# The second layer's input projection inside the first layer's tail block, in two halves of the tokens

### What is the reference?

```python
mod = jnp.dot(jax.nn.silu(c), ada_w) + ada_b
sh1, sc1, g1, sh2, sc2, g2 = jnp.split(mod[:, None, :], 6, axis=-1)
h = rmsnorm(x, norms[0]) * (1 + sc1) + sh1
aq, ak, av, af, bq, bk, bv, bg, ca, cb = split_cols(jnp.dot(h, w_in))
logf = jax.nn.log_sigmoid((af + b_f).astype(F32))
...
q_b = rope(bq.reshape(n, L, HB, DKB), pos)
k_b = rope(bk.reshape(n, L, HB, DKB), pos) * (DKB ** -0.5)
...
u = ca * jax.nn.sigmoid(cb)
cv, conv_state = causal_dwconv(conv_ctx, u, conv_w, conv_b)
...
mix = jnp.dot(jnp.concatenate([o_a, o_b, o_c], axis=-1), w_o)
x = x + g1 * rmsnorm(mix, norms[1])
h2 = rmsnorm(x, norms[2]) * (1 + sc2) + sh2
up, ffn_state = causal_dwconv(ffn_ctx, jnp.dot(h2, ffn_up), ffn_conv_w, ffn_conv_b)
a, b = jnp.split(up, 2, axis=-1)
f = jnp.dot(jax.nn.silu(a) * b, ffn_down)
x = x + g2 * rmsnorm(f, norms[3])
```

### Which lines change?

The second layer no longer has a project block. Its 11 weight tiles go twice through the tail's ring of three weight buffers, first for the 512 columns of the first half (as soon as the last down-projection tile has run), then for the 520 columns of the second half. The second half's last norm is computed on VectorE and ScalarE while TensorE works on the first half. In the first pass VectorE makes the low parts of the weight tiles, in the second GpSimd. VectorE applies 32 taps of the second layer's convolution there, and the mixer of that layer applies 30, three per pass. All 24 pairs of modulation tiles of the second layer are computed within the second half of the first layer's MLP, where 8 were before. The first layer's project block is as it was, but for its name's argument. Buffers that both blocks need now lie in one place (`k_box`), and the entry's input rows lie in `cat`. The semaphores and buffers that the new code uses, the second pass of the samples, and the reading of results on ScalarE are left out of the diff below.

```diff
-TAPS_EARLY = 50
+TAPS_EARLY = (50, 32)
...
+        TAPS, TAPS_STEP = 2 * CONV_W - TAPS_EARLY[L], 1 + 2 * L
...
-                if 1 <= p <= 2 * CONV_W - TAPS_EARLY:
-                    clink(conv_tap(k, dve, TAPS_EARLY + p - 1))
+                if p >= 1:
+                    for n in range(TAPS_STEP * (p - 1), min(TAPS_STEP * p, TAPS)):
...
+PROJECT = 11
+FIRST_POOL = N_ITEMS + PROJECT
...
+                        ALU.subtract).then_inc(self.pool_low if n >= FIRST_POOL else self.dve_low if n >= FIRST_DVE else self.lo_done, 1)
...
+        MODS, MW, MOD_BATCH = MOD_PARTS // 2, 2 * P, 8
+        mod_at = lambda b: 4 + b + b // MOD_BATCH + (b >= 2 * MOD_BATCH)
+        MOD_AT = {divmod(mod_at(b), 2): b for b in range(MODS)}
+        MOD_TURN = {divmod(mod_at(b) + 1, 2): b for b in range(MODS)}
...
+        NEXT_COLS = [COL_F, COL_CA + DC, COL_CA, COL_CA + DC + P, COL_CA + P] + [COL_BQ + P * j for j in range(6)]
...
+        def next_place(hf, m):
+            if hf:
+                return slot[(0, 2, 1)[m % 3]], HALF_BASE[1]
+            return ((misc[0], 0), (slot[0], 0), (slot[0], BANK), (slot[2], 0), (slot[2], BANK))[m % 5]
...
+            def load_next(hf, m):
+                w_next = d["w_in"][L + 1].rearrange("(k p) n -> p k n", p=P)
+                st.load(sp, next_item(hf, m), w_next[:, :, NEXT_COLS[m]:NEXT_COLS[m] + P])
...
-                w_next = d["w_in"][L + 1].rearrange("(k p) n -> p k n", p=P)
-                for slot_, item, col in ((1, N_ITEMS - 3, COL_F), (0, N_ITEMS - 1, COL_CA + DC)):
-                    st.split(sp, item)
-                    sp.dma_start(k.w_raw[slot_][:, :, :], w_next[:, :, col:col + P]).then_inc(st.loaded[slot_], 16)
+                for m in range(3):
+                    load_next(0, m)
...
+            if not final:
+                for m in range(3, PROJECT):
+                    load_next(0, m)
+                    if m == 5:
+                        st.passed(sp, N_ITEMS - 1)
+                        sp.dma_start(rope[:, :, :], d["rope"].rearrange("p (a n) -> p a n", a=2)).then_inc(rope_loaded, 16)
+                    if m == 8:
+                        sp.wait_ge(ends[1].dve_added, KD)
+                        sp.wait_ge(ends[1].samp, 3)
+                        sp.dma_start(k.x_hold.rearrange("p (a b) -> p a b", b=NT), k.x[:, :, :]).then_inc(x_held, 16)
+                load_next(1, 0)
+                sp.wait_ge(ends[1].dve_low, KD)
...
+                for m in range(1, PROJECT):
+                    load_next(1, m)
...
                 if b == 0:
                     pe.wait_ge(pad_ready, 1)
+                elif b % MOD_BATCH == 0:
+                    pe.wait_ge(mod_read, b // MOD_BATCH)
...
+                            mod_turn(MOD_TURN[i, half])
+                        if (i, half) in MOD_AT:
+                            mod_product(MOD_AT[i, half])
                     if half or kk != 4:
...
+            def next_hook(hf, m):
+                def hook(kk):
+                    if (hf, m) == (1, 0):
+                        ends[1].pe_norm(pe, kk)
+                    if (hf, m, kk) == (0, 0, 4):
+                        pe.wait_ge(ends[1].acc_done, KD - 1)
+                        ends[1].pe_sums(pe, ends[1].acc)
+                    if (hf, m, kk) == (0, 1, 4):
+                        ends[1].pe_rb(pe, 0)
+                    if (hf, m, kk) == (0, 2, 4):
+                        turn_forget(0)
+                    if (hf, m, kk) == (0, 5, 6):
+                        pe.wait_ge(ends[1].acc_done, 2 * (KD - 1))
+                        ends[1].pe_sums(pe, ends[1].acc)
+                    if (hf, m, kk) == (0, 6, 6):
+                        ends[1].pe_rb(pe, 1)
+                    if (hf, m, kk) == (1, 1, 4):
+                        turn_states()
+                    if (hf, m, kk) == (1, 2, 4):
+                        turn_taps()
+                        turn_forget(1)
+                    if (hf, m, kk) == (1, 6, 4):
+                        turn_conv()
+                return hook
+
+            if not final:
+                for hf in range(2):
+                    for m in range(PROJECT):
+                        n = next_item(hf, m)
+                        st.ready(pe, n)
+                        if (hf, m) == (0, 1):
+                            pe.wait_ge(gathered, KD * PAIRS)
+                        elif hf == 0 and m >= 5:
+                            next_freed(pe, 0, m - 5)
+                        elif hf and m < 2:
+                            for earlier in ((1, 2, 6, 7), (3, 4, 8, 9))[m]:
+                                next_freed(pe, 0, earlier)
+                        elif hf and m >= 3:
+                            next_freed(pe, 1, m - 3)
+                        out, at = next_place(hf, m)
+                        half_product(pe, k, st, n, out, at, hf, next_hook(hf, m)).then_inc(st.used, 1)
 
         @block.gpsimd
         @block.gpsimd
         def _(pool):
             for n in range(2, FIRST_DVE):
                 st.low(pool, n)
             if not final:
-                for n, s_ in enumerate((1, 0)):
-                    pool.wait_ge(next_hi, n + 1)
-                    pool.tensor_tensor(k.w_lo[s_][:, :, :], k.w_raw[s_][:, :, :], k.w_hi[s_][:, :, :].bitcast(F32),
-                                       ALU.subtract).then_inc(k.quiet, 1)
+                for m in range(PROJECT):
+                    st.low(pool, next_item(1, m))
+                pool.wait_ge(mix_hi, 1)
+                pool.tensor_tensor(k.w_lo[0][:, :, :], k.w_raw[0][:, :, :], k.w_hi[0][:, :, :].bitcast(F32),
+                                   ALU.subtract).then_inc(k.quiet, 1)
...
+            def next_on_act():
+                st.high(act, N_ITEMS)
+                take(squares3, 5)
+                st.high(act, N_ITEMS + 1)
+                take(squares3, 3)
+                st.high(act, N_ITEMS + 2)
+                for hf in range(2):
+                    for m in range(PROJECT):
+                        if m not in (2, 4):
+                            next_read(hf, m)
+                        n = next_item(hf, m) + 3
+                        if n < N_ITEMS + 2 * PROJECT:
+                            st.high(act, n)
+                        if hf == 0:
+                            take(squares5, {1: 1, 2: 3, 3: 3, 4: 1}.get(m, 0))
+                            take(shifts5, {6: 2, 7: 3, 8: 3}.get(m, 0))
+                        elif m == 8:
+                            forget_terms()
+                        elif m == 9:
+                            act.wait_ge(n_tail_turned, 1)
+                            act.activation(tail[:, :], misc[1][0:38, 64:64 + DC], ACT.Copy).then_inc(n_tail_done, 1)
+                            st.passed(act, next_item(1, 9))
+                            act.wait_ge(st.loaded[0], 16 * ((next_item(1, 9) - 2) // 3 + 2))
+                            act.activation(k.w_hi[0][:, :, :], k.w_raw[0][:, :, :], ACT.Copy).then_inc(mix_hi, 1)
+
...
+            def next_gate(hf, j):
+                m, cols, w = 2 + 2 * j, next_cols(hf), HALF_W[hf]
+                dve.wait_ge(act_free, 9 * hf + 2 + j)
+                dve.wait_ge(st.used, next_item(hf, m) + 1)
+                dve.tensor_tensor(u_next[:, j, cols], next_out(hf, m), box[:, 1 - j, 0:w], ALU.mult).then_inc(dve_free, 1)
...
+            def next_on_dve():
+                st.low(dve, N_ITEMS + 2)
+                steps = ends[1].on_dve(dve)
+                take(steps, 1)
+                for n in (3, 4):
+                    take(steps, 2)
+                    st.low(dve, N_ITEMS + n)
+                take(steps, 2)
+                next_gate(0, 0)
+                st.low(dve, N_ITEMS + 5)
+                take(steps, 2)
+                st.low(dve, N_ITEMS + 6)
+                take(steps, 3)
+                next_gate(0, 1)
+                st.low(dve, N_ITEMS + 7)
+                take(steps, 1)
+                st.low(dve, N_ITEMS + 8)
+                take(steps, 3)
+                st.low(dve, N_ITEMS + 9)
+                take(steps, 3)
+                st.low(dve, N_ITEMS + 10)
+                take(steps, 3)
+                dve.tensor_copy(k.mod[:, 5], last_part).then_inc(k.quiet, 1)
+                for i in range(4):
+                    next_rope(0, i)
+                nlink = Link(dve, conv_link)
+                dve.wait_ge(n_ctx_turned, 1)
+                nlink(dve.tensor_copy(cctx[:, :, :], misc[0][:, 0:480].rearrange("p (j n) -> p j n", j=2)))
+                dve.wait_ge(f_turned, 2)
+                dve.tensor_copy(k.vecs[:, 2:4, 0:88], misc[1][:, 324:500].rearrange("p (a n) -> p a n", n=88)).then_inc(k.quiet, 1)
+                dve.tensor_tensor(z[:, :].rearrange("p (c h) -> p c h", h=HA),
+                                  misc[1][:, 0:TC * HA].rearrange("p (c h) -> p c h", h=HA), bc(bf[:, :], 1, TC),
+                                  ALU.add).then_inc(z_link, 1)
+                next_gate(1, 0)
+                dve.wait_ge(dve_free, 3)
```

(92 more changed lines are left out.)

243 lines of the change are left out of this document (162 added, 81 removed).

### What did one profiled run look like?

One profiled execution on the slowest core, in us unless ns is written; L12 is line 12 of the kernel. 1 busy time (PEld: TensorE's weight loads), 2 busy tenths in 40 slices (PEclk: granted clock), 3 DMA queues, 4 the chain that ended last, 5 costly groups with the idle time before them and its releaser, 6 DMA issues. The chain is left out here.

```text
span 2880.4 us, 46373 instructions
## 1 busy us (share of the span) xinstructions
PE 2752.8 (96%) x18620; PEld 2440.1 (85%) x18620; DVE 1772.8 (62%) x2865; ACT 1190.6 (41%) x1925; POOL 195.0 (7%) x101
## 2 busy tenths in 40 slices
PE   6999999899999999999949999999999999999998
PEld 4888888788788899999938889887877888999997
DVE  5593445556766765676756743554667667667655
ACT  3241334544444444444422313344444445544444
POOL 1221100110000000000011210102000000000000
PEclk7999999999999999999969999999999999999999
DMA  6842223443333344232228312334333333323322
GB/s 223 250 121 60 68 67 96 118 139 95 93 97 89 94 141 147 81 96 89 70 93 226 90 43 68 88 89 132 129 91 96 95 95 96 89 79 91 95 87 86
DMA packets 439452, 302.02 MB, mean 105 GB/s; under 512 B 28061, under 2 KB 402437, under 8 KB 438438
## 3 DMA queue, kind: packets, MB, share of 16 engines
q1 hardware_dynamic: 433205, 289.39, 34.2%
q10 hardware_dynamic: 6033, 9.67, 1.1%
HBM read 276.07 MB, written 23.78 MB: 104 GB/s over the span
## 5 line engine op out<-in xcount | busy, mean ns | idle before, releaser
L1761 PE MATMUL tslot<-h_hi,w_hi 128*128 128x260 f32 (+1 forms) x2496 | 674.9, 325 | 9.6 <-DVE h_lo L2565 6.2
L1761 PE MATMUL tslot<-h_hi,w_lo 128*128 128x260 f32 (+1 forms) x2496 | 667.0, 322 | 0.0
L1761 PE MATMUL tslot<-h_lo,w_hi 128*128 128x260 f32 (+1 forms) x2496 | 664.9, 321 | 0.0
L1761 PEld LDWEIGHTS tslot<-h_hi,w_hi 128*128 128x128 f32 x2496 | 416.4, 190 | 55.2 <-issue 9.9
L1761 PEld LDWEIGHTS tslot<-h_hi,w_lo 128*128 128x128 f32 x2496 | 415.4, 189 | 37.8
L1761 PEld LDWEIGHTS tslot<-h_lo,w_hi 128*128 128x128 f32 x2496 | 415.6, 190 | 37.2
L1732 ACT ACTIVATE w_hi<-w_raw 128x1024 fp32r<-128x1024 f32 x292 | 307.1, 1052 | 330.0 <-PE tslot L2187 308.4
L1736 DVE TENSOR_TENSOR w_lo<-w_raw,w_hi 128x1024 fp32r<-128x1024 f32 x276 | 336.1, 1218 | 3.1 <-ACT w_hi L1732 3.1
L2650 DVE TENSOR_TENSOR cat<-cat,tslot 128x512 f32<-128x512 f32 (+1 forms) x320 | 220.4, 690 | 185.7 <-PE tslot L2187 185.0
L2187 PE MATMUL tslot<-f_hi,w_hi 128*128 128x260 f32 (+1 forms) x1056 | 283.7, 323 | 6.9 <-DVE w_lo L1736 4.2
L2613 DVE SCALAR_TENSOR_TENSOR bufs<-bufs,vecs 128x512 f32<-128x512 f32 x176 | 132.0, 750 | 252.5 <-ACT bufs L2442 252.3
(11 more groups left out here) (370 smaller groups left out, 3798.7 us busy)
## 6 DMA issues: line engine op xcount, KB each, us to landing
w_raw<-in_ffn_up_dram SPq DMA_DIRECT2D x176, 512.0 KB, 3.9
w_raw<-in_ffn_down_dram SPq DMA_DIRECT2D x88, 512.0 KB, 3.8
x_res<-in_ada_w_dram SPq DMA_DIRECT2D x64, 512.0 KB, 5.3
w_raw<-in_w_in_dram SPq DMA_DIRECT2D x48, 512.0 KB, 4.6
w_raw<-in_w_o_dram SPq DMA_DIRECT2D x32, 512.0 KB, 5.5
x_hold<-x_res SPq DMA_DIRECT2D x2, 4128.0 KB, 17.0
x_res<-x_hold SPq DMA_DIRECT2D x2, 4128.0 KB, 12.7
a_raw<-in_ada_w_dram SPq DMA_DIRECT2D x4, 2048.0 KB, 22.4
```

The costliest lines, as they stand in the source:

```text
L1761: last = pe.matmul(out[:, at + a:at + b], w[:, kk, :], x[:, kk, t0 + a:t0 + b], start=(kk == 0 and first), stop=(kk == KD - 1 and w is w_lo))
```

### How fast was the old version?

| what | value |
|---|---|
| time, median of 3 (lowest to highest) | 2892.43 us (2884.91 to 2892.48) |
| the profiled execution: its own time, its span | 2882.91 us, 2880.4 us |
| TensorE (PE) busy in the span | 2752.8 us, 96% |
| VectorE (DVE), ScalarE (ACT), GpSimd (POOL) busy | 62%, 41%, 7% |
| granted TensorE clock, as share of full: 1380-1420 us, 1440-1450, 1450-1490, 1490-1500, 1500-1510, 1510-1640 | 1.00, 0.75, 0.50, 0.86, 0.83, 1.00 |
| TensorE busy in 1440-1490 us, in 1490-1640 us | 9.4 us of 50, 149.2 us of 150 |
| VectorE busy in 1440-1490 us, in 1600-1640 us | 38.1 us of 50, 38.05 us of 40 |
| one low part of a weight tile on VectorE, mean | 1.218 us |
| one low part of a weight tile on GpSimd, mean of two | 2.3 us |
| one load of a 512 KB input-projection tile, to landing | 4.6 us |

### What was predicted before the run?

TensorE was taken to bound the kernel nearly everywhere (96% busy). The block falls from 204 to 140 us; with 25 us of modulation put back 39 are saved, less 8 for clock and stalls: 2861 us, 8 in 10 between 2845 and 2881.

### Faster or slower?

New time over old: 1.0148, so slower.

The changed kernel takes 2932.59 us (median of 4; 2925.89 to 2937.99), the kernel before 2892.39 us (median of 4). The ratio is 1.0148, with a 95% interval of 1.0132 to 1.0163: 40 us slower. The profiled execution took 2925.89 us, its span is 2923.7 us.

A forecast was written before the change was run, and what follows sets the result against it.

The forecast's parts named there:

- neither saved nor dearer: Second layer's modulation moved into the MLP: its 25 us of TensorE work leave the project block and cost 25 us there.
- The rival: MLP: each of 16 moved modulation pairs stalls the stream about 3.5 us, 56 us lost, about 2917 us; slower: 0.06.
- The 8 us that were taken off for stalls and clock: Taken off the 39 us saving for a low clock after new idle time and weight-ring stalls in the MLP.
- The covered norm: Last down tile to project's end: first half's 11 half tiles cover VectorE's norm, 140 us instead of 204.
- the 5.7 that the 63 rest on: Projection's first pass: some 5.7 us per half tile, 11 of them 63 us, plus a few us waiting for sums.
- 77 were predicted: Projection's second pass: VectorE needs about 77 us: 16 to the first gate, 32 taps at 1.3, rotary steps, small sums.
- 13 had been put down: End of the projection's second pass: VectorE ends the block, TensorE idle some 13 us before that.
- two more taps fit in a pass: Mixer passes of 7.1 us, VectorE idle 3 to 4 us of each: two more taps of 1.25 us fit.

### Why was the prediction wrong?

It said 2861 us (2845 to 2881), with a chance of 0.87 for faster; the kernel took 2932.6 us, 40 us more than before.

**The main cause.** The change puts 24 pairs of modulation tiles, not 8, into the MLP's second half, nearly one per up-projection tile. Each product gives a row; ScalarE copies it, and TensorE turns it in the middle of the next tile. ScalarE's copy stands in its program behind the readout of the tile that TensorE works on at the product, behind the making of a weight's high part and, for every other pair, behind a gate. TensorE, the engine that bounds this stage, waited for it 18 times, 29.3 us in all, and ran at a granted clock of 0.93 to 0.98 of full where it had had 0.97 to 1.00. With nothing changed but the place of this copy, ahead of the readout, the kernel took 2885.3 us, 47 us less, and the same as before (ratio 0.9993, interval 0.9979 to 1.0006). That is shown. The added weight transfers aren't the cause: with 21 of the 24 left out the kernel still took 2926.7 us.

**The step that failed.** The prediction had the modulation's matmuls "neither saved nor dearer" in the MLP, "25 us off here, 25 us on there": they were priced by their busy time in the old place, as if they were free to move. The matmuls themselves came near that: in the new place TensorE was busy with them for 31.0 us more (43.6 against 12.6). But the MLP ended 77.4 us later. The rest, 46 us, is 34.4 us of waits (29.3 for ScalarE's copy; 5.1 for VectorE, which must read a batch of turned rows before the next batch goes into their place) and some 12 us of lower clock and small waits. What was not looked at is the order of the other engine beside TensorE. The date was as tight in the old place, the second layer's project block: there TensorE turned each row 5.7 us after its product, and never waited, because ScalarE's program had the copy ahead of the tile's readout and ScalarE waited for the product (0.1 to 3.6 us from product to copy). In the MLP the copy was late before the change too (7.2 to 12.7 us after the product), but with a pair in every other tile only, the turn came 11.6 to 23.0 us after. The change took the near date of the one and the late copy of the other.

**The rival had the right form.** The prediction's way to a slower kernel was a stall of about 3.5 us for each of the 16 moved pairs, 56 us in all, with the time 2917 us. A slower kernel was given 0.06. Measured: 18 waits of 1.6 us on average; with the clock, what the place of the copy cost was 41.5 us of the MLP and 47 us of the medians. The 8 us that were taken off for stalls and clock should have been this term. The 3.5 us were read from how long ScalarE waited for TensorE in the old place, and not the other way round, so that the size came near is in part luck.

**The covered norm.** From the MLP's end to the project's end the prediction had 140 us for 204; it was 160.6 us, and 163.1 us for 208.9 to the mixer's start. The mechanism was right: the first pass of the projection covers the norm (67 us where 63 were predicted; 129 us for 22 half tiles are 5.9 us each, not the 5.7 that the 63 rest on). The second pass was mis-sized, 93.5 us to VectorE's end where 77 were predicted:

- A tap (one multiply-add of VectorE over some 1,000 columns, of which the convolution has 62) was put at 1.3 us. The 32 taps took 54.1 us, 1.69 us each: the median was 1.27 us, the longest 3.4 us. With the low parts of the weight tiles, which GpSimd forms in this pass, cut to 8 of 128 columns eleven taps took 14.4 us, not 20.5, and the kernel 16 us less, some 4 us of it because the second weight tile came sooner. So here a tap and a GpSimd low part hold each other up. The Trainium skill says so in "SBUF — State Buffer", section "SBUF: two separate sides": an operation of VectorE with two inputs in SBUF, the on-chip memory, against one of GpSimd that reads there, locks a shared pair of ports for its whole length. A tap is such an operation, and this case's trace agrees: each of the seven long taps (2.5 to 3.4 us) started while a GpSimd low part ran and ended about 1.1 us after its end; a tap that had started first kept its 1.27 us, and then the low part took 2.4 to 3.1 us, where alone it takes 2.35. The trace of the kernel before had it already: 4 of its 48 taps took 3.3 us, and all 48 took 69.1 us, 1.44 us each.
- The first gate of the second pass (VectorE's product that the taps need as their input) came 27 us into it, not 16: the second weight tile was 3.7 us late (3 to 5 had been predicted), TensorE's clock was 0.71 in the ten microseconds around that wait, and three small side products came in between. What each of these three cost was not measured.
- TensorE then waited 18.0 us for the mixer, 15.5 of it before VectorE's end, where 13 had been put down. With the copy moved and the mixer's taps behind the update, leaving out twenty of these taps brought the wait from 18.4 to 2.1 us and the time down by 11 us.

**The mixer.** That two more taps fit in a pass was wrong as built. VectorE had 3 to 4 us idle per pass, and two taps are 2.5 us, but the idle time lay in another place: the taps stood ahead of the update of the retention state, for which TensorE waited (8.7 us in 6 waits), and the pass grew from 7.1 to 9.1 us. From the first to the eighth of these passes it was 62.1 us, not 49.8; all that follows the mixer's start took 11.7 us more. With the copy moved, and the taps put behind the update, the same number of them, the pass was 7.1 us again, and the kernel took 2869.5 us, 16 us less than with the copy moved alone.

**The sum as it came out**, from the profiled executions, in us:

| part | predicted | changed kernel | with the copy moved alone |
|---|---|---|---|
| MLP | +25, and 8 for stalls and clock | +77.4 | +35.9 |
| from there to the mixer | -64 | -45.8 | -47.0 |
| the mixer and all behind it | 0 | +11.7 | +13.5 |
| sum | -31 | +43.3 | +2.4 |

In the medians the changed kernel's sum is +40.2. Of the 74 us between forecast and measurement, 44 lie in the MLP, 18 in the projection, most of them in its second pass, and 12 behind the mixer's start. With the copy moved alone, the gain of the covered norm just pays for the modulation's work in the MLP and the longer mixer.

### What carries over to other kernels?

When small products are moved into the stream of an engine that is never idle, price not only their busy time but every wait that they put into that engine's order: find the other engine's step between product and use, see what stands ahead of it in that engine's program, and compare the time that leaves with the time to the use. Idle time of an engine is room for more work only where that work may wait; put it behind the step that the bounding engine waits for, not ahead. A median price per instruction hides what a busy neighbour engine does to some of them: look at the longest too.

### What did the runs show of the hardware?

- After a wait of TensorE of 2.25 us and about 1.5 us of small modulation matmuls the granted clock was 0.57 of full for 4 us: two matmuls of 260 columns took 0.64 us instead of 0.40 us.
- A VectorE tap of 1.27 us took up to 3.4 us where it started during GpSimd's subtraction over a whole weight tile of 1,024 elements per partition (2.35 us alone); the subtraction took up to 3.1 us where the tap had started first. With 64 elements per partition on GpSimd eleven taps took 1.31 us each.
- DMA at 129 to 149 GB/s instead of 64 to 91 GB/s, from 1040 to 1340 us in the MLP, with 21 more loads of 1 MB, went with a median that was 6 us higher (2932.6 against 2926.7 us).
